# Expert weight units of the up and down projections loaded in pairs, with four more places for up units

## The edit

The tables are laid in memory by pairs of units, so that a partition of a pair is 8 KB in one run, and SyncE loads a pair with one transfer. All up units go by pairs. Of the down units, those at the first two of the eight places still come one at a time. Up units now have eight places: the four of the ring and four in a new tensor `w_wide`, laid over `w_hi` and `w_lo`. A pair waits for what held the place of its second unit. The last four up units go to the ring again, behind units 120 to 123. ScalarE waits for up unit 123 before the first cut of a down unit.

```diff
+    with nc.sbuf_tensor("w_wide", [128, 2 * NHL * CUT], F32) as wide:
+        pass
     wh = ctx.enter_context(nc.sbuf_tensor("w_hi", [128, NHL * CUT], F32R))
     wl = ctx.enter_context(nc.sbuf_tensor("w_lo", [128, NHL * CUT], F32R))
...
-    plan += [("peer_u", T["peer_u"][u], UNIT, 0) for u in range(128)]
-    plan += [("peer_v", T["peer_v"][u], UNIT, 2) for u in range(128)]
+    plan += [("peer_u", T["peer_u"][u // 2][:, UNIT * (u % 2):UNIT * (u % 2) + UNIT], UNIT, 0) for u in range(128)]
+    plan += [("peer_v", T["peer_v"][u // 2][:, UNIT * (u % 2):UNIT * (u % 2) + UNIT], UNIT, 2) for u in range(128)]
...
+        if i < first_u:
+            return OFF_RING + (i % NRAW) * UNIT, ring_in[i % NRAW], i // NRAW + 1, i - NRAW
         if m < 0:
-            return OFF_RING + (i % NRAW) * UNIT, ring_in[i % NRAW], i // NRAW + 1, i - NRAW
+            u = i - first_u
+            r, first = u % NRAW, u % NRAW // 2 * 2
+            if u % NDEEP < NRAW or u >= 128 - NRAW:
+                before = i - NRAW if u < NRAW or u >= 128 - NRAW else i - NDEEP
+                return OFF_RING + r * UNIT, ring_in[first], first_u // NRAW + (u + NRAW) // NDEEP + 1, before
+            return r * UNIT, wide_in[first // 2], u // NDEEP + 1, i - NDEEP if u >= NDEEP else None
         if k < NDEEP - NRAW:
-            return DEEP[k], deep_in[k], turn + 1, i - NDEEP if turn else None
+            return DEEP[k], deep_in[k - k // 3], turn + 1, i - NDEEP if turn else None
...
+            if first_u <= i < first_v or i >= first_v and (i - first_v) % NDEEP >= 2:
+                if i % 2 == 0:
+                    continue
+                if before is None and i < first_v:
+                    e.wait_ge(w_used.sem, end["peer_wq"])
+                elif before is not None and plan[before][0] == "peer_u":
+                    e.wait_ge(*u_done["unit", before - first_u])
+                elif before is not None:
+                    e.wait_ge(lo_cut.sem, last_cut[before] + 1)
+                name, first = ("peer_u", first_u) if i < first_v else ("peer_v", first_v)
+                e.dma_start(raw_pair(i - 1), T[name][(i - first) // 2]).then_inc(landed, 16)
+                continue
...
             elif what == "cut":
+                e.wait_ge(*u_done["unit", 123])
                 at["last"] = end["peer_wq"] + 1
                 cut_ahead()
...
-    r["peer_u"] = u.transpose(1, 3, 2, 0).reshape(128, 128, 1024)
-    r["peer_v"] = a["peer_v_2"][0].reshape(128, 128, 1024).transpose(1, 0, 2)
+    r["peer_u"] = u.transpose(1, 3, 2, 0).reshape(64, 2, 128, 1024).transpose(0, 2, 1, 3).reshape(64, 128, 2048)
+    v = a["peer_v_2"][0].reshape(128, 128, 1024).transpose(1, 0, 2)
+    r["peer_v"] = v.reshape(64, 2, 128, 1024).transpose(0, 2, 1, 3).reshape(64, 128, 2048)
```

More of the change, by code:

```diff
@@ L162, in build_in @@
     ring_in = [sem(f"ring_in{i}") for i in range(NRAW)]
+    wide_in = [sem(f"wide_in{i}") for i in range(2)]
     deep_in = [sem(f"deep_in{i}") for i in range(NDEEP - NRAW)]
@@ L285, in raw_place, with in_weights, raw_pair @@
         turn, k = divmod(m, NDEEP)
+        if i < first_u:
+            return OFF_RING + (i % NRAW) * UNIT, ring_in[i % NRAW], i // NRAW + 1, i - NRAW
         if m < 0:
-            return OFF_RING + (i % NRAW) * UNIT, ring_in[i % NRAW], i // NRAW + 1, i - NRAW
+            u = i - first_u
[4 more added lines that the diff above has]
+            return r * UNIT, wide_in[first // 2], u // NDEEP + 1, i - NDEEP if u >= NDEEP else None
         if k < NDEEP - NRAW:
-            return DEEP[k], deep_in[k], turn + 1, i - NDEEP if turn else None
+            return DEEP[k], deep_in[k - k // 3], turn + 1, i - NDEEP if turn else None
         r = (first_v + k) % NRAW
-        loaded = (first_v - 1 - r) // NRAW + 1
-        return OFF_RING + r * UNIT, ring_in[r], loaded + turn + 1, i - NDEEP if turn else first_v - NRAW + k % NRAW
+        loaded = first_u // NRAW + 17
+        return OFF_RING + r * UNIT, ring_in[r - r % 2], loaded + turn + 1, i - NDEEP if turn else first_v - NRAW + k % NRAW
+    def in_weights(i):
+        u = i - first_u
+        return 0 <= u < 128 - NRAW and u % NDEEP >= NRAW
     def raw(i):
         o = raw_place(i)[0]
+        if in_weights(i):
+            return wide[:, o:o + UNIT]
         return ar[:, o:o + plan[i][2]]
+    def raw_pair(i):
+        o = raw_place(i)[0]
+        return (wide if in_weights(i) else ar)[:, o:o + 2 * UNIT]
     def raw_in(i):
@@ L3446, in _arrays @@
     r["u_rows"] = a["peer_u_2"][0].reshape(128, 128, 1024).transpose(1, 0, 2).reshape(16384, 1024)
-    r["v_rows"] = r["peer_v"].reshape(16384, 1024)
+    r["v_rows"] = v.reshape(16384, 1024)
     return {k: np.ascontiguousarray(v) for k, v in r.items()}
```

## The computation

```python
def peer_ffn(h, wq, keys, u_tab, v_tab):        # u_tab, v_tab: 16384 x 1024, f32
    ...
        q = (ht @ wq).reshape(t, PEER_HEADS, 2, PEER_DK)
        ...
        top, pos = lax.top_k(cand, PEER_TOPK)
        eidx = jnp.take_along_axis(cidx, pos, axis=-1)
        g = jax.nn.softmax(top, axis=-1).astype(ht.dtype)
        u = u_tab[eidx]
        v = v_tab[eidx]
        a = jax.nn.gelu(jnp.einsum('thkd,td->thk', u, ht))
        return jnp.einsum('thk,thkd->td', g * a, v)
```

## Baseline

| what | value |
|---|---|
| time, median of three runs | 1413.55 us |
| the three runs | 1414.87, 1412.48, 1413.55 us |
| span of the profiled execution | 1415.1 us |
| PE busy | 1379.8 us, 98% |
| DVE / ACT / POOL busy | 80% / 55% / 33% |
| bytes moved | 371.78 MB, mean 263 GB/s |
| loads of up and of down units | 128 and 128, 512 KB each |
| up units issued | from 755.4 to 1113.9 us |
| first product of the down stage | 1126.36 us |

### Its profile

The page is one execution under the profiler, slowest core; times in us unless marked ns, Lnnn a source line. Parts: engine busy times, 40 slices in busy tenths (PEclk is TensorE's granted clock), DMA queues, the critical chain, the costliest instruction groups (busy, mean ns, idle before and its releaser), DMA issues.

```text
span 1415.1 us, 28156 instructions
## 1 busy us (share of the span) xinstructions
PE 1379.8 (98%) x10837; PEld 1284.1 (91%) x10837; DVE 1136.0 (80%) x2313; ACT 772.5 (55%) x1574; POOL 466.9 (33%) x436
## 2 busy tenths in 40 slices
PE   9899999998999999999999999999999899999998
PEld 7678998877889998888899999999999899999998
DVE  5776996787768889877667899577677699999997
ACT  6875886853355455577464301343333366666665
POOL 7800001000200000001100033688878448568671
PEclk9999999999999999999999999999999999999999
DMA  7305554652369899843444599999999999999994
GB/s 270 96 17 187 178 168 147 194 179 63 128 210 352 308 333 344 298 161 105 125 134 140 173 352 366 388 383 385 365 360 355 381 365 397 401 374 389 401 380 158
DMA packets 102579, 371.78 MB, mean 263 GB/s; under 512 B 11424, under 2 KB 11568, under 8 KB 102320
## 3 DMA queue, kind: packets, MB, share of 16 engines
q1 hardware_dynamic: 68096, 245.71, 49.2%
q0 software_dynamic: 26576, 97.02, 18.2%
q10 hardware_dynamic: 7776, 27.27, 5.3%
HBM read 368.90 MB, written 1.05 MB: 261 GB/s over the span
## 4 chain that ended last, share of the span: by engine, by line
PE 68%; DVE 11%; DMA 8%; POOL 6%; ACT 3%; issue 3%; SPq 0%; DVEq 0%; ACTq 0%
PE ps L668 66%; DMA arena<-in_u_rows,arena 6%; DVE arena L1423 4%; POOL arena L3281 3%; POOL arena L3270 3%; DVE arena L2206 2%; DVE w_lo L1423 2%; ACT arena L2350 1%; DMA arena<-in_v_rows,arena 1%; ACT w_hi L2353 1%; PE ps L886 1%; DMA arena<-in_peer_v 1%; PE ps L1013 0%; ACT arena L2353 0%; DVE arena L1426 0%
## 5 line engine op out<-in xcount | busy, mean ns | idle before, releaser
L2353 ACT ACTIVATE w_hi<-arena 128x512 fp32r<-128x512 f32 x680 | 422.1, 626 | 273.8 <-PE ps L668 259.1
L1423 DVE TENSOR_TENSOR w_lo<-arena,w_hi 128x512 fp32r<-128x512 f32 x680 | 453.4, 687 | 137.9 <-ACT w_hi L2353 135.1
L668 PE MATMUL ps<-act_hi_lo,w_hi 128*128 128x256 f32 (+1 forms) x2496 | 547.7, 313 | 5.6 <-DVE w_lo L1423 2.1
L668 PE MATMUL ps<-arena 128*128 128x168 f32 (+7 forms) x4798 | 471.4, 279 | 14.6 <-ACT arena L2350 3.9
L668 PEld LDWEIGHTS ps<-arena 128*128 128x128 f32 (+3 forms) x4798 | 442.6, 166 | 38.5 <-issue 17.4
L668 PE MATMUL ps<-act_hi_lo,w_lo 128*128 128x168 f32 (+1 forms) x1760 | 456.8, 260 | 0.1
L668 PEld LDWEIGHTS ps<-act_hi_lo,w_hi 128*128 128x128 f32 x2496 | 422.0, 190 | 10.8 <-ACT w_hi L2353 4.6
L668 PEld LDWEIGHTS ps<-act_hi_lo,w_lo 128*128 128x128 f32 x1760 | 337.8, 192 | 0.2 <-issue 0.2
L668 PE MATMUL ps<-w_hi,act_hi_lo 128*128 128x512 f32 (+2 forms) x960 | 300.5, 389 | 7.5 <-DVE w_lo L1423 3.1
L3270 POOL DMA_INDIRECT arena<-in_v_rows,arena x88 | 188.2, 2138 | 109.3 <-DVE arena L1429 104.2
L668 PEld LDWEIGHTS ps<-w_hi,act_hi_lo 128*128 128x128 f32 x960 | 179.3, 188 | 48.7 <-issue 9.9
(11 more groups left out here) (106 smaller groups left out, 722.4 us busy)
## 6 DMA issues: line engine op xcount, KB each, us to landing
arena<-in_w_ff SPq DMA_DIRECT2D x128, 512.0 KB, 4.1
arena<-in_peer_u SPq DMA_DIRECT2D x128, 512.0 KB, 6.6
arena<-in_peer_v SPq DMA_DIRECT2D x128, 512.0 KB, 6.5
arena<-in_w_ada ACTq DMA_DIRECT2D x48, 512.0 KB, 6.3
arena<-in_w_glu SPq DMA_DIRECT2D x16, 512.0 KB, 4.2
arena<-in_peer_wq SPq DMA_DIRECT2D x16, 512.0 KB, 3.6
arena<-in_w_in SPq DMA_DIRECT2D x12, 512.0 KB, 4.6
arena<-in_w_conv SPq DMA_DIRECT2D x12, 512.0 KB, 4.0
```

Source lines behind the costliest of these rows:

```text
L668: return e.matmul(o, l, r, start=start, stop=stop)
L1423: return e.tensor_tensor(o, a, b, op)
L2353: return e.activation(o, a, ACT.Copy)
```

## Measured

The kernel needs nearly the same time, 0.41% more.

The changed kernel took 1420.16 us at the median of seven runs (1417.68 to 1421.93), the kernel before 1413.01 us (1409.85 to 1417.64). The ratio is 1.0041 with a 95% interval of 1.0025 to 1.0057: slower, by 6 us at the ratio. It was run twice more beside other kernels and gave 1.0067 (1.0049 to 1.0084) and 1.0062 (1.0032 to 1.0091).

A forecast was written before the change was run, and what follows sets the result against it. TensorE was taken to set the pace where the change acts. The terms -2.2 (late up units), -1 (gathers) and +1 (the end) summed to about -2 us: 1411.5 us, range 1405.5 to 1417.

The forecast's parts named there:

- Eight places remove late up units: Up stage: loads start up to eight units ahead instead of four, removing TensorE's waits in the middle, about -2.2 us.
- Fewer and larger loads shorten the gathers' trips: Shared DMA engines: fewer, larger loads may shorten the gathers' trips a little, about -1 us by estimate.
- The last two pairs: End of up stage: units 124 to 127 start late, 2 to 3 us new waiting; net +1 us after smaller waits.
- The down stage has nothing to win from other loads: Down stage: ScalarE waits only once, 4.8 us, for a down unit, so only the stage's start can win.
- The strongest way to the other side: One-megabyte loads crowd out gathers, TensorE waits at some 40 spreads, last pairs late: 1419 us; slower by over 0.2%: 0.24.

The follow-up runs named there:

- the first profile: Profile of the changed kernel from its first measurement against the kernel before: 1420.16 us, ratio 1.0041 (1.0025 to 1.0057).
- the third chip: The changed kernel run again beside two others on another chip, against the kernel before: 1424.27 us, ratio 1.0062 (1.0032 to 1.0091).

## Looking back

### Why the prediction was wrong

**The main cause.** Loading units two at a time made the kernel slower. With the same eight places but every unit loaded alone the kernel took 1415.71 us, a ratio of 1.0008 (0.9991 to 1.0024) to the kernel before; with the pairs, on the same chip, 1424.27 us, 1.0062 (1.0032 to 1.0091). It isn't the 8 KB run, as far as the times tell: two transfers of 512 KB issued together, in 4 KB runs, gave 1.0062 (1.0035 to 1.0089) on another chip. Three things come with a pair and weren't taken apart: its load starts later, when the second of its places is free; two units load at once; and the tables lie in memory by pairs.

**The forecast** was 1411.5 us, 2 us faster, and at most 1417; the changed kernel took 1420.16. It was made of four terms.

*Eight places remove late up units: -2.2 us.* The waits did go: TensorE waited for up units in five places before, 3.2 us in all, and after the change only at the end of the stage. But the time they freed wasn't won. With eight places and no pairs the ratio is 1.0008. The first 46 up units run beside the picking of experts on VectorE, and TensorE reached the end of that sooner and waited there: 1.75 us before, 3.35 in the change, and 5.01 and 5.79 with eight single places. The granted clock from 870 to 890 us fell from 1.00 to 0.91. Behind the picking TensorE waited for ScalarE, 1.9 us before and 7.6, 10.0 and 2.3 in three profiles of the change. I counted waits of TensorE as if nothing stood behind them; VectorE and ScalarE did. This step failed.

*Fewer and larger loads shorten the gathers' trips: -1 us.* No measured number stood behind this term, and in the down stage it failed in its direction: the gathers landed in 10.2 us at the median instead of 8.7, and loads of twice the size moved no more bytes, 387 GB/s against 389. From 880 to 1080 us the gathers landed in 8.5, 8.2 and 7.4 us at the median in three profiles of the change, against 8.0 before, so that nothing steady is shown there. One gather did gain, the first: it landed in 4.4 or 4.5 us in all five profiles with pairs along the up stage, and in 6.9 to 8.4 in the five others. With it VectorE's wait of 1.85 us went, and the picking ended 108.0 us after the first up product instead of 109.9. That win was lost again further on. The page "DMA: Bandwidth & Descriptors" of the Trainium skill, in its section Bandwidth, says to batch transfers to 1 MiB or more for three quarters of the peak or more. The trace shows no gain from that here, where 512 KB loads and gathers together already moved 389 GB/s.

*The last two pairs: 2 to 3 us of waiting, net +1.* The mechanism was right and the net price too small. The forecast put the wait before units 124 and 125; there it was 0.25 us. The last pair, which starts only when unit 123 is done, made TensorE wait 3.33 us, and the products behind it ran partly at the lower clock: 32 of them took 7.58 us, the 32 ahead of them 4.83. From the end of unit 123 to the first down product it was 14.4 to 15.7 us in four profiles with those pairs and 9.9 to 13.8 in six without. The means are 15.0 and 11.9, so the net price in the profiles is about 3 us. As two pairs in the kernel before, alone, the ratio was 1.0019 (0.9999 to 1.0039).

*The down stage has nothing to win from other loads.* That was right, and half the truth: it had something to lose. VectorE takes gathered rows and low parts in one order, so a late gather stops TensorE. In one profiled run of the change GpSimd took 10.39 us to issue a gather, VectorE waited 5.2 us for the row and TensorE 4.4 us for VectorE, and the down stage took 282.8 us instead of 275.8. The long issue goes with the stall in all ten profiles, and it hangs on VectorE: it passed two of VectorE's row products, where shorter issues end, and ended 0.87 us after VectorE began an operation with one tensor as input. The page "SBUF — State Buffer" of the Trainium skill, section "SBUF: two separate sides", says that GpSimd can't write the descriptors of its own DMAs while VectorE runs an operation that takes the port they share, and names copies. No run here shows that it was the port, and VectorE ran subtractions and products of two tensors, not copies.

The strongest way to the other side, one-megabyte loads that crowd out the gathers so that TensorE waits along the up stage, and pairs that land late at the end, for 1419 us, came nearest to what was measured. In the first profile both parts were there: 5.7 us more of waiting for ScalarE, though in six places of up to 2.5 us and not a little at each of some 40, and 3.2 us more at the end. On the third chip the first part was 0.4 us, and the stall in the down stage, which it didn't have, cost 7.0.

**What stays open.** How the loss is shared. Down pairs alone gave 1.0009 (0.9979 to 1.0039), the last two up pairs alone 1.0019, and taking those two pairs out of the change left its time where it was, 1.0067 beside 1.0062 on one chip (on another 1.0034, 1.0001 to 1.0067). So no part alone is the whole. Late gathers with less slack could make stalls in the down stage more frequent: seven of 12 runs of the change on one chip are above 1423 us and none of 23 before is above 1420.39. That the seven all have such a stall wasn't seen, one of them was profiled. The stall isn't the pairs' alone either: one profile with eight single places had two, and another none. In the middle of the up stage three profiles of the change gave 238.5, 243.8 and 232.1 us against 234.4 before, so that no steady loss there is shown. Over the five profiles with pairs along the up stage the mean is 237.1 us, over the five others 233.7, and TensorE's waits for ScalarE are 5.3 and 2.0 us in the mean. Counted from the first up product the picking ended at 108.0 and 110.1 us in the mean. An estimate from these means, without stalls in the down stage, is a loss of 3.4 us in the middle and 3.1 at the end less 2.1 at the picking, about 4 us. A kernel with pairs in the middle of the up stage and single down units wasn't tried.

### What to carry to other kernels

Before counting a removed wait as won, ask what the engine reaches sooner and who makes that ready: here TensorE reached the picking on VectorE sooner and waited there. Loading two buffers at once waits for the later of the two to come free and puts twice the bytes into the queue at once; here, at 389 GB/s, that moved no more bytes, and the gathers of the other queue landed in 10.2 us instead of 8.7. And when single stalls come and go between runs, one profile on either side can't share out 6 us: time the parts beside each other on the same chip.

### What the runs showed of the hardware

A wait of TensorE can cost more than itself. After the 3.33 us at the end of the up stage the granted clock was 0.55 from 1126 to 1131 us and 1.00 in the 5 us behind that; a level of 0.5 is 1.2 GHz, 1.00 is 2.4. After a wait of 4.44 us in the down stage it was 0.51 from 1327 to 1332 us, and that stage took 7.0 us longer. After a wait of 2.45 us in the middle of the up stage it stayed at 1.00 from 936.5 to 942 us.

GpSimd's issue of a gather isn't steady beside a busy VectorE: 0.94 us at the shortest, 2.77 at the median, 10.39 at the longest in one down stage. Its end is tied to what VectorE does. In the kernel before, from 1140 to 1380 us, 44 of the 53 issues over 1.5 us ended 0.86 to 0.92 us after VectorE began a row product (SCALAR_TENSOR_TENSOR), whether they had taken 2.35, 2.77 or 3.37 us. The issues of 10 us and more, in five profiles, passed two or three such products. They ended 0.82 us after VectorE fell idle, for want of the late row, or 0.87 or 0.88 us after it began a TENSOR_SCALAR. Why an issue passes a row product isn't shown.
